# The low part of each weight piece: from one GpSimd subtraction to two halves, one on VectorE and one on GpSimd

## The edit

Each subtraction of 1024 columns on GpSimd becomes two of 512 columns. GpSimd makes the second half of a piece, VectorE the first. There are two semaphores in place of one; TensorE waits for the first half ahead of the first block of 512 columns and for the second half ahead of the second block, and the load of a ring buffer waits for both. VectorE's 68 halves are put between its other instructions, mostly so that the half of a piece comes three pieces ahead of the one that TensorE is at. The activation work of the memory norm on VectorE (`gain_and_split`) is pulled apart: its gains come after the halves of pieces 7 to 10, its low parts after those of pieces 11 and 12. GpSimd no longer waits after each subtraction, only once at the end.

```
+        lo_ready = [sem("lo_first_ready"), sem("lo_second_ready")]
...
+        def weight_lo(w, kk):
+            cols = slice(kk * GW, (kk + 1) * GW)
+            return [w_lo[:, w % RING, cols], raw[:, w % RING, cols], w_hi[:, w % RING, cols].bitcast(F32)]
...
                 if w >= RING:
-                    sp.wait_ge(lo_ready, w - RING + 1)
+                    sp.wait_ge(lo_ready[0], w - RING + 1)
+                    sp.wait_ge(lo_ready[1], w - RING + 1)
...
             for w in range(len(PIECES)):
                 pool.wait_ge(hi_ready, w + 1)
-                step(nc.gpsimd.tensor_tensor(w_lo[:, w % RING, :], raw[:, w % RING, :],
-                                             w_hi[:, w % RING, :].bitcast(F32), ALU.subtract), lo_ready, w + 1)
+                nc.gpsimd.tensor_tensor(*weight_lo(w, 1), ALU.subtract).then_inc(lo_ready[1], 1)
...
+            def split_weights(first, last):
+                for w in range(first, last):
+                    dve.wait_ge(hi_ready, w + 1)
+                    nc.vector.tensor_tensor(*weight_lo(w, 0), ALU.subtract).then_inc(lo_ready[0], 1)
...
-            gain_and_split(0, pair_a, 0)
+            gain_tile(0, 0)
+            split_tile(pair_a, 0, 0)
+            split_weights(0, 1)
+            gain_tile(0, 1)
+            split_tile(pair_a, 1, 0)
+            split_weights(1, 4)
...
+                if l == 3:
+                    split_weights(4, 5)
...
+            split_weights(5, 7)
             dve.wait_ge(lb_exp, 2)
...
-            gain_and_split(1, pair_b, 4)
+            split_weights(7, 11)
+            for t in range(TT):
+                gain_tile(1, t)
...
+            split_weights(11, 13)
+            for t in range(TT):
+                split_tile(pair_b, t, 4)
+            split_weights(13, 15)
...
+            split_weights(15, 17)
             dve.wait_ge(log_ready, 2)
...
             differences(0)
+            split_weights(17, 19)
             for item in order:
                 kind, i = item[0], item[1]
+                if kind == "proj":
+                    split_weights(AT[i, item[2]] + 3, AT[i, item[2]] + 4)
...
                 if norm == 2:
                     norm_gain(2, 1)
+                    split_weights(AT[X_Q0, 0], AT[X_Q0, 2])
                     rows_lo(pair_a, 0, 11)
                     rows_lo(pair_a, 1, 12)
                     norm_gain(2, 2)
                     norm_gain(2, 3)
+                    split_weights(AT[X_Q0, 2], AT[X_Q0, 3])
                     rows_lo(pair_a, 2, 13)
                     rows_lo(pair_a, 3, 14)
+                    split_weights(AT[X_Q0, 3], AT[X_Q1, 0])
...
             def feature_piece(g, p, bank, pair):
                 w = AT[g, p]
-                pe.wait_ge(lo_ready, w + 1)
                 for kk in range(2):
+                    pe.wait_ge(lo_ready[kk], w + 1)
```

More of the change, by code:

```diff
@@ L235, in build @@
         piece_loaded = [sem(f"piece_loaded{s}") for s in range(RING)]
-        hi_ready, lo_ready, piece_used = sem("hi_ready"), sem("lo_ready"), sem("piece_used")
+        hi_ready, piece_used = sem("hi_ready"), sem("piece_used")
+        lo_ready = [sem("lo_first_ready"), sem("lo_second_ready")]
         pair_hi, pair_ready = sem("pair_hi"), sem("pair_ready")
@@ L461, in _ @@
                 pool.wait_ge(hi_ready, w + 1)
-                step(nc.gpsimd.tensor_tensor(w_lo[:, w % RING, :], raw[:, w % RING, :],
-                                             w_hi[:, w % RING, :].bitcast(F32), ALU.subtract), lo_ready, w + 1)
+                nc.gpsimd.tensor_tensor(*weight_lo(w, 1), ALU.subtract).then_inc(lo_ready[1], 1)
+            for done in lo_ready:
+                pool.wait_ge(done, len(PIECES))
             zeroed = [b[p:p + n, :] for b in (b1_sb, b2_sb) for p, n in ((32, 32), (64, 64))]
@@ L780, in rows_lo, with gain_tile, split_tile @@
                                         pair[0][:, chunks, cols].bitcast(F32), ALU.subtract).then_inc(pair_ready, 1)
[L782 to L788, removed]
+            def split_weights(first, last):
+                for w in range(first, last):
+                    dve.wait_ge(hi_ready, w + 1)
+                    nc.vector.tensor_tensor(*weight_lo(w, 0), ALU.subtract).then_inc(lo_ready[0], 1)
+            def gain_tile(norm, t):
+                for n in (2 * t, 2 * t + 1):
+                    norm_gain(norm, n)
+            def split_tile(pair, t, hi_before):
+                for n in (2 * t, 2 * t + 1):
+                    rows_lo(pair, n, hi_before + n + 1)
             dve.wait_ge(gains_turned, 1)
@@ L934, in _ @@
                     ins.then_inc(head_kept, 1)
+            split_weights(AT[W_O1, 1], AT[X_V1, 0])
             dve.wait_ge(pair_hi, 9)
@@ L951, in _ @@
                                     sgate.rearrange("p (t d) -> p t d", t=TT), ALU.mult).then_inc(hg_mix_ready, 1)
+            split_weights(AT[X_V1, 0], AT[W_O0, 2])
             dve.wait_ge(mix_turned, 2)
@@ L955, in _ @@
                                     ALU.mult).then_inc(mixT_ready, 1)
+            split_weights(AT[W_O0, 2], AT[W_O1, 2])
             dve.wait_ge(pair_hi, 10)
@@ L959, in _ @@
                                     ALU.subtract).then_inc(pair_ready, 1)
+            split_weights(AT[W_O1, 2], AT[X_V1, 2])
             def add_residual(first_group, bank_of):
@@ L975, in add_residual @@
                             norm_rows(norm, 0, h, hn)
+                            if norm == 2:
+                                split_weights(AT[X_V1, 2], AT[X_V1, 2] + 1)
+                if norm == 2:
+                    split_weights(AT[X_V1, 3], AT[X_V1, 3] + 1)
                 norm_gain(norm, 0)
@@ L1012, in keep_output @@
                                         B_hi[:, 2 * n:2 * n + 2, :].bitcast(F32), ALU.subtract).then_inc(xo_kept, 1)
[L1014 to L1019, removed]
+            first = AT[C_O1, 0]
+            split_weights(AT[X_Q1, 0], first)
+            row_max(0)
+            split_weights(first, first + 1)
+            scale_probs(0)
+            row_max(1)
+            split_weights(first + 1, first + 2)
+            scale_probs(1)
+            split_weights(first + 2, first + 3)
+            keep_output(0)
+            split_weights(first + 3, first + 5)
+            keep_output(1)
+            row_max(2)
+            scale_probs(2)
+            row_max(3)
+            split_weights(first + 5, first + 6)
+            scale_probs(3)
+            split_weights(first + 6, first + 7)
+            keep_output(2)
+            split_weights(first + 7, first + 8)
+            keep_output(3)
             add_residual(C_O0, (6, 2))
```

## The computation

```
hn   = rmsnorm(h, ln_mix_g)
proj = hn @ w_in                      # 1024 x 3584: q, k, v of attention; q, f, i, g of a gated recurrence
mix  = concat(attention(q, k, v), hgrn2(gq, gf, gi) normed and gated)
h    = h + mix @ w_out
h    = h + softmax((rmsnorm(h) @ wq_x) @ k_mem.T / 16) @ v_mem @ wo_x   # k_mem, v_mem = rmsnorm(mem) @ wkv_x
h    = h + moe_ffn(rmsnorm(h))        # top 4 of 32 experts, all weights streamed
out  = rmsnorm(h, ln_f_g)
```

## Where the time went without the edit

| what | before |
|---|---|
| time, median of 3 runs | 1290.78 us (1290.35 to 1291.42) |
| time of the profiled execution, and its span | 1289.75 us, 1287.8 us |
| TensorE busy in the span | 1231.1 us (96%) |
| VectorE, ScalarE, GpSimd busy in the span | 375.1, 264.9, 189.8 us |
| the 68 subtractions for `w_lo` on GpSimd (L462) | 169.3 us, 2490 ns each |
| TensorE busy in 0 to 25, 50 to 75, 75 to 100 us | 13.34, 21.63, 21.12 us |
| TensorE busy in 125 to 150, 150 to 175, 225 to 250 us | 21.92, 23.00, 18.72 us |
| VectorE busy in 25 to 50, 50 to 75, 150 to 175 us | 23.79, 22.98, 21.82 us |

### Profiler output for the unedited kernel

How to read it: one execution, slowest core, us unless ns; L and a number is a source line. 1 busy time by engine, 2 the same in 40 slices (tenths; PEclk the granted TensorE clock), 3 DMA queues, 4 the chain that set the end, 5 groups by cost and what they waited for, 6 DMA issues and landing times.

```text
span 1287.8 us, 19266 instructions
## 1 busy us (share of the span) xinstructions
PE 1231.1 (96%) x7310; PEld 592.6 (46%) x7311; DVE 375.1 (29%) x749; ACT 264.9 (21%) x416; POOL 189.8 (15%) x100
## 2 busy tenths in 40 slices
PE   6889899897899999999999999999999999999997
PEld 6877788784333333333333333333333333333332
DVE  6985954325111111221111211111112111121113
ACT  7545335444111111111111111111111111111112
POOL 6675456654000000000000000000000000000000
PEclk9999999898999999999999999999999999999999
DMA  6443233955999999999999999899999999999991
GB/s 234 133 149 126 91 126 129 364 225 193 360 385 418 418 418 418 418 418 418 418 418 417 417 417 417 332 411 419 418 418 418 418 418 418 418 417 417 417 417 56
DMA packets 92853, 442.97 MB, mean 344 GB/s; under 512 B 8620, under 2 KB 8664, under 8 KB 60024
## 3 DMA queue, kind: packets, MB, share of 16 engines
q1 hardware_dynamic: 92584, 441.65, 85.6%
q0 software_dynamic: 240, 0.92, 0.2%
HBM read 441.49 MB, written 1.05 MB: 344 GB/s over the span
## 4 chain that ended last, share of the span: by engine, by line
PE 82%; DVE 13%; ACT 3%; issue 1%; DMA 0%; DVEq 0%; SPq 0%; ACTq 0%
PE ps L1510 35%; PE ps L1532 17%; PE ps L1208 10%; PE ps L1540 9%; PE ps L1523 3%; PE ps L1454 2%; DVE front_ring L1160 2%; DVE front_ring L1155 2%; DVE front_ring L1165 2%; PE ps L1517 2%; ACT front_ring L744 2%; PE ps L1295 1%; DVE expert_ring L812 1%; DVE expert_ring L855 1%; DVE expert_ring L811 1%
## 5 line engine op out<-in xcount | busy, mean ns | idle before, releaser
L1510 PE MATMUL ps<-expert_ring,front_ring 128*64 128x512 f32 x2048 | 448.1, 595 | 5.6 <-issue 5.6
L1510 PEld LDWEIGHTS ps<-expert_ring,front_ring 128*64 128x64 f32 x2048 | 144.6, 137 | 305.4 <-issue 305.4
L462 POOL TENSOR_TENSOR w_lo<-front_ring,w_hi 128x1024 fp32r<-128x1024 f32 x68 | 169.3, 2490 | 113.8 <-ACT w_hi L523 112.2
L744 ACT ACTIVATE front_ring<-front_ring 128x512 f32<-128x512 f32 x32 | 20.2, 630 | 786.4 <-DVE front_ring L1155 786.4
L1155 DVE TENSOR_SCALAR front_ring<-ps 128x512 f32<-128x512 f32 x32 | 22.1, 692 | 495.4 <-PE ps L1510 495.4
L1540 PE MATMUL ps<-front_ring 128*128 128x512 f32 x256 | 118.4, 605 | 0.0
L1532 PE MATMUL ps<-expert_ring,front_ring 128*64 128x512 f32 x512 | 112.6, 592 | 0.0
L1170 DVE COPY front_ring<-ps 128x512 f32<-128x512 f32 x32 | 22.1, 692 | 257.5 <-PE ps L1532 257.5
L523 ACT ACTIVATE w_hi<-front_ring 128x1024 fp32r<-128x1024 f32 x68 | 70.9, 1051 | 44.4 <-PE ps L1208 44.3
L1540 PEld LDWEIGHTS ps<-front_ring 128*128 128x128 f32 x256 | 46.0, 189 | 72.0 <-issue 45.9
L1208 PE MATMUL ps<-A_hi,w_hi 128*128 128x256 f32 x192 | 57.8, 301 | 13.8 <-DVE A_lo L779 10.4
(11 more groups left out here) (243 smaller groups left out, 1254.1 us busy)
## 6 DMA issues: line engine op xcount, KB each, us to landing
expert_ring<-in_w_dram SPq DMA_DIRECT2D x319, 1024.0 KB, 10.3
KxT<-in_w_dram SPq DMA_DIRECT2D x16, 1024.0 KB, 10.5
qxT<-in_w_dram SPq DMA_DIRECT2D x16, 1024.0 KB, 11.4
Vx<-in_w_dram SPq DMA_DIRECT2D x16, 1024.0 KB, 12.2
hnT<-in_w_dram SPq DMA_DIRECT2D x16, 1024.0 KB, 13.0
front_ring<-in_w_in_dram SPq DMA_DIRECT2D x28, 512.0 KB, 3.6
front_ring<-in_wkv_x_dram SPq DMA_DIRECT2D x16, 512.0 KB, 3.6
front_ring<-in_w_out_dram SPq DMA_DIRECT2D x8, 512.0 KB, 3.7
```

What stands on the lines that cost most here:

```text
L462: step(nc.gpsimd.tensor_tensor(w_lo[:, w % RING, :], raw[:, w % RING, :], w_hi[:, w % RING, :].bitcast(F32), ALU.subtract), lo_ready, w + 1)
L744: nc.scalar.activation(sig, glu, ACT.Sigmoid, scale=ALPHA).then_inc(sig_ready, 1)
L1510: last = nc.tensor.matmul(ps[64 * j:64 * j + 64, 4 + c, :], src[:, k, :], expert_ring[:, k, j * 1024 + c * GW:j * 1024 + (c + 1) * GW], st ...
```

## Forecast, written ahead of the run

TensorE was taken to bound the first 300 us, its idle time hanging mostly on VectorE and GpSimd. Gains of 3.4, 2 and 1 us summed to 6.4, of which 5.8 were kept: 1285.0 us, range 1279.0 to 1291.5 us.

## Timing with the edit

Faster: a run takes 0.95% less time than it did.

| what | before | after |
|---|---|---|
| time, median | 1290.79 us (1290.35 to 1291.42, 4 runs) | 1278.77 us (1275.83 to 1281.06, 4 runs) |
| span of the profiled execution | 1287.8 us | 1276.8 us |
| start of the loop over the experts, from there to the end | 317.7 us, 970.1 us | 308.2 us, 968.6 us |
| first decay-level product / first transpose of the mixed heads | 80.0 / 185.2 us | 76.5 / 178.8 us |
| first product of the cross-attention scores / of the router | 250.1 / 303.1 us | 242.4 / 293.7 us |

The kernel is 12.0 us faster: the ratio is 0.9905, with a 95% interval from 0.9884 to 0.9926. In a second comparison of five runs it took 1278.72 us beside 1290.24 us, a ratio of 0.9914 [0.9901, 0.9928].

What follows compares the result with a forecast made beforehand.

Steps and rivals of the forecast that it cites:

- The direction and the mechanism: First 300 us: GpSimd's subtractions hold up VectorE, on which TensorE's idle time mostly hangs; half-width instructions make the kernel faster, chance 0.68.
- The size of the relief: VectorE in the first 300 us: a GpSimd instruction takes about 1.3 us, half of 2.64, so each hold-up is about halved.
- four splits: In TensorE's two waits of 10.4 us for activation low parts, about four held-up VectorE splits lose 1.2 us each.
- the levels and the softmax: In 9.0 us of TensorE waits, hold-ups shorten by some 2 us, new halves take 1 us back: 1 us gained.
- The price of VectorE's halves: VectorE gets 68 halves of 0.645 us; three or four precede activation splits, and those before levels and softmax cost 1 us.
- The idle time: TensorE, first 300 us: the sum takes 6.4 us off, of which 5.8 are kept for waits that reappear elsewhere.
- The wait of 3.4 us for GpSimd's piece: TensorE's wait for a weight piece goes: the piece is ready sooner and VectorE, its masks done earlier, no longer delays ScalarE.
- The way to the other side: Full VectorE stretches, halves behind level waits, TensorE waiting for them: idle grows 5 us, about 1296 us; chance of slower 0.16.

## Review

### Why the gain was twice what was predicted

**Main cause.** The gain comes from GpSimd's instructions being half as long, so that each of them holds VectorE up for half as long. Cutting the one instruction in two, with all of the work left on GpSimd and nothing else changed, took 1277.72 us beside 1290.24 us: 12.5 us, where the whole change, beside the same runs of before, gained 11.5 us. The move of half of the work to VectorE, which the change is named after, adds nothing on balance. With VectorE's 68 halves left out (nobody makes the first half of a piece, TensorE reads the high part in its place and waits for no first half) the kernel took 1263.21 us, 26.7 us less than before. So half as much work on GpSimd, with no first half to wait for, is worth about 14 us beyond the cut, and the halves on VectorE, with the waits for them, take about 14 us back; how much of that is VectorE's time and how much the waits was not separated. Compared at the same kind of wait, the move is worth a little: with TensorE waiting for both halves ahead of a piece, the change took 0.9881 of the time before and the cut 0.9908; with TensorE waiting for single halves, the change took 0.9905 and 0.9914, and a kernel with both halves on GpSimd 0.9926. That is 1.5 to 3.5 us, with intervals that overlap in each pair.

How it becomes time is read from the stretch up to the loop over the experts (us; busy time of PE, PEld, DVE, ACT and POOL, with instructions; PEclk, DMA share, GB/s). Before:

```profile
0.00:317.70 317.70, 279.23 (x1872) 243.03 (x1873) 194.26 (x292) 156.34 (x243) 187.92 (x99) 0.96 0.52 179
```

The change:

```profile
0.00:308.20 308.20, 276.74 (x1872) 241.77 (x1873) 203.90 (x360) 156.58 (x243) 121.72 (x99) 0.96 0.55 185
```

The cut alone:

```profile
0.00:306.20 306.20, 274.34 (x1870) 239.95 (x1871) 177.38 (x292) 156.79 (x243) 204.70 (x167) 0.98 0.56 186
```

VectorE's halves left out:

```profile
0.00:291.00 291.00, 269.44 (x1872) 236.65 (x1873) 150.93 (x292) 156.72 (x243) 109.73 (x99) 0.99 0.58 196
```

TensorE's idle time (stretch less busy) goes from 38.5 us to 31.5, 31.9 and 21.6 us, and its busy time falls as well, for the same products. That goes with the granted clock. It shows best from the first decay-level product to the first transpose of the mixed heads: there TensorE is busy for 100.1 us before, at a mean of 0.97 of 2.4 GHz, for 98.7 us at 0.98 in the change, and for 97.1 us at 1.00 in each of the other two. Over the whole stretch the means are 0.96, 0.96, 0.98 and 0.99, so the change as a whole won no clock, and the rest of its 2.5 us is not traced. In the change, 7.0 us are idle time, 2.5 us busy time, and 1.5 us come in the loop, within what the loop varies by: between 965.1 and 970.1 us in the traces of before, the change and the variants with all low parts made. The remaining 1.0 us of the 12.0 lies between these two executions and the medians.

**The direction and the mechanism: right.** The forecast was that GpSimd's subtractions hold VectorE up, and that TensorE's idle time hangs on this. Cutting GpSimd's instruction, and nothing else, shows it with 12.5 us.

**The size of the relief: the step that failed.** I took each hold-up as about halved, since GpSimd's instruction is half as long, and priced it at 1.2 us for each of four splits, 2 us for the levels and the softmax and 3.4 us for one wait: 10.2 us in all. Measured with VectorE's halves left out, 26.7 us are gained; between the two profiled executions TensorE's idle time ahead of the loop falls by 16.9 us and its busy time by 9.8 us. A hold-up is not only shorter; with half as much work on GpSimd, most instructions of VectorE no longer meet one. The activation splits took 1372 ns on average before and 684 ns after, where undisturbed ones take about 680 ns: their hold-up is gone, not halved. With the instruction cut and all of the work left on GpSimd they still took 1244 ns. One line of the masks went from 1541 to 577 ns, where 293 ns is undisturbed: less than a quarter of the excess is left. I had the maximum right and forgot that the number falls too.

**The price of VectorE's halves: also too small.** I counted the few halves that stand ahead of a known wait, 3.8 us with rounding (10.2 less the 6.4 us of the sum). They cost 13 to 15 us; between the two profiled executions, with and without them, 9.9 us of idle and 7.3 us of busy time of TensorE ahead of the loop. A half takes 0.67 us undisturbed and 0.82 us on average, stands in each chain of levels, and one, behind the masks, made TensorE wait for 4.0 us until 35.8 us.

**The idle time came out near by luck.** The two terms were too small by factors of 1.7 (16.9 beside 10.2 us) and 2.6 (9.9 beside 3.8 us), and these errors nearly cancel: the sum had 6.4 us less idle time, cut to 5.8 for waits elsewhere, and 7.0 us were measured. The parts differ even so. The waits for low parts of activations fell by 3.6 us where I had 2, those of levels and softmax by 5.4 us where I had 1, and those for low parts of weights, said to fall by 3.4 us, rose by 2.2 us.

**The wait of 3.4 us for GpSimd's piece: right for itself, but replaced.** It went, and the wait of 4.0 us for VectorE's half came in the same stage. In the cut alone it did not go away: the waits for low parts of weights came to 3.8 us.

**TensorE's busy time: put at nothing.** I priced idle time alone. In the change the busy time of the products ahead of the loop fell by 2.5 us, in the cut alone by 4.9 us, beside 6.6 us of idle time. With the 1.5 us of the loop, which no step of mine touches, this is most of what lies between the 5.8 us forecast and the 12.0 us measured.

**TensorE's wait for single halves: no part of the gain.** With TensorE waiting for both halves ahead of a piece the kernel took 1273.75 us beside 1289.91 us, a ratio of 0.9881 where the change has 0.9905 and 0.9914; why it is even lower is open. Of the 6.7 us between the profiled executions 3.5 us lie in the loop, whose code is the same.

**The way to the other side** (VectorE is too full, TensorE waits for its halves, and the kernel gets slower by 5 us): such waits did come, 5.6 us in all, but did not outweigh the relief.

### What to carry to other kernels

When one engine's instructions hold another's up, first cut them shorter where they stand; it is one edit, here it brought all of the gain, and it needs no new order of work. It helps least where the held-up instructions are short and many: each of them still waits once, for half as long, and twelve in a row did so here where seven had. Price a reduction of such work by both factors, how long one hold-up is and how many instructions still meet one, and read both from minimum, median and maximum of an instruction's duration. Work moved to the engine that was held up is paid in its chains: compare with the move left out before you credit the move.

### What the runs showed of the hardware

For the forms shown here, VectorE and GpSimd exclude each other by whole instructions, and the first to start wins. In the change both engines start on the same piece; the timelines of VectorE and then of GpSimd (start us, us):

```profile
41.65 0.69 DVE L794 TENSOR_TENSOR w_lo<-front_ring,w_hi 128x512 fp32r<-128x512 f32 x1 [1.45 <-ACT w_hi L531]
```

```profile
41.69 1.80 POOL L469 TENSOR_TENSOR w_lo<-front_ring,w_hi 128x512 fp32r<-128x512 f32 x1 [7.08 <-ACT w_hi L531]
```

VectorE's takes its plain 0.69 us, and GpSimd's, 1.27 us at the least, takes 1.80 us: the rest, 0.53 us, is most of the 0.65 us for which VectorE's ran beside it. This is why GpSimd's mean is 1520 ns. In the cut alone its total for low parts rose from 169.3 to 186.1 us; about 12 of these 17 us are the plain length of two instructions, 2 x 1266 ns beside 2360 ns at the least for one.

Not all of VectorE's instructions are held up. In the trace before, a line with one input in PSUM and one in SBUF, and a reciprocal with one input in SBUF:

```profile
L773 DVE TENSOR_TENSOR hnT<-ps,gain_cols x16: 675/682/692, 9.1 to 302.3; 128x512 f32<-128x512 f32 x16
```

```profile
L866 DVE RECIPROCAL expert_ring<-expert_ring x8: 953/953/954, 134.3 to 170.2; 128x128 f32<-128x128 f32 x8
```

None of these 24 took more than 17 ns over its minimum. Nine of them ran beside a subtraction of GpSimd, six of the first line and three of the second, five and one of them for their whole length. One of these, within the three pieces that GpSimd made from 222.98 us on:

```profile
223.20 0.69 DVE L773 TENSOR_TENSOR hnT<-ps,gain_cols 128x512 f32<-128x512 f32 x1 [2.40 <-PE ps L1200]
```

One input in SBUF does not settle it: the masks' `tensor_scalar` with one tensor input took up to 2409 ns, where 226 ns is undisturbed. The Trainium skill, "SBUF — State Buffer", section "Who interferes with whom", has the same rule: a VectorE instruction with two inputs in SBUF contends with a GpSimd instruction that reads SBUF, and the one that issues first holds the shared ports for its whole length. The rows of `tensor_tensor` above agree in both directions: held up with both inputs in SBUF, not with one in PSUM.
